# Gate stage of a PEER decoder layer: the U split moved to VectorE, one-hots built two groups ahead, gate products in two single-pass parts

## The chip, the cores and the metric

The program runs on one core of a Trainium2 chip. The metric is the device time of one execution in microseconds (us); three runs of the kernel before took 2173.11, 2176.63 and 2177.69 us, median 2176.63 us. Engines: PE is TensorE (PEld its weight loads), DVE is VectorE, ACT is ScalarE, POOL is GpSimd, SP issues DMAs.

## The reference, cut to what matters

One layer of a decoder for 512 prompt tokens and 32 sample tokens, width 1024. Its second half is PEER, a retrieval over 128 x 128 single-neuron experts:

```python
def block(xt):
    q = (xt @ w_query).astype(jnp.float32).reshape(PEER_BLOCK, PEER_HEADS, D_QUERY)
    ...
    eidx = jnp.take_along_axis(cidx, pos, axis=-1)      # 8 heads x 16 experts of each token
    g = jax.nn.softmax(top, axis=-1)
    hid = jnp.einsum("thkd,td->thk", u_tab[eidx].astype(jnp.float32), xt.astype(jnp.float32))
    a = g * jax.nn.gelu(hid, approximate=False)
    return jnp.einsum("thk,thkd->td", a, v_tab[eidx].astype(jnp.float32))
```

## The kernel before, in words

The last 384 prompt tokens are computed densely: `hp = U x` for every expert (128 tiles of 128 experts), gelu, times a gate matrix that is zero where a token did not choose the expert, times V. The first 128 prompt tokens and the 32 sample tokens are computed by gathering the chosen rows of U and V with indirect DMAs. The program is a row of blocks; inside a block each engine has its own instruction list in a fixed order, and semaphores tie the lists. The change lies in the gate stage (lines 1311 to 1522), between the query stage and the V stage.

The gate stage does three jobs at once, in six bodies (`NI` = 6):

- **Hidden tiles**, 12 to a body (`GTI` = 12). SP loads a tile of U into `uw` (512 KB, two buffers, L1008), ACT writes its rounded copy `uhi` (L1013), POOL subtracts to get the rest `ulo` (`u_split_lo`, L1015 to 1017), and PE runs 24 products of 384 columns in the rounded format `float32r` (`mm3`, L221 to 223, eight blocks of three). ACT applies gelu and stores (L1033, L1035). ACT's copy of tile m + 2 waits for the products of tile m, and SP's next load into a buffer waits for the subtraction (`u_lo`).
- **Gate groups**, 16 to a body (`N2` = 16), four tokens each. For a token DVE compares a ramp `iota` with the token's 128 slots: `oh` marks the second half of the expert index (L1426, one operand per partition), `og` marks the first half and multiplies by the gate (L1427, two operands per partition). PE multiplies them in `float32` (L1356), which the trace shows as two instructions for each product, so eight for a group. ACT evacuates the group into `gst` (L1494), which is stored every eight groups (2 MB, L1485). The slots come from `slotT`, cut into `chunkT` by a POOL copy (L1370), two cuts to a body.
- **Row dots**, 25 to a body: POOL issues an indirect DMA of 128 rows of U (`fetch_row`, L1378) into one of five buffers, DVE multiplies it with the tokens and sums (`dot`, L1436), and the buffer is fetched again once its dot is done.

What sets the order: DVE alternates one group of one-hots with one or two dots (L1447 to 1455). PE and ACT go by half tiles, with a group after three halves out of four and two after some (`interleave`, L1331). POOL's list is, for each tile, the subtraction and then two fetches (L1381 to 1392), so that a fetch stands behind a subtraction that waits for ACT. After the six bodies DVE does the last ten dots (L1459), POOL fetches the last rows and then subtracts the last two U tiles (L1400 to 1403), and PE multiplies the last four tiles. The V stage starts when all engines have left the block.

## Time and profile before

| | us |
|---|---|
| median of three runs | 2176.63 |
| the profiled execution, whole | 2182.27 |
| its span in the profile | 2180.6 |
| PE busy in the span | 1831.0 (84%) |
| DVE busy | 1431.8 (66%) |
| POOL busy | 757.7 (35%) |
| ACT busy | 735.2 (34%) |
| gate stage, DVE's first one-hot to the V stage's first DVE instruction | 553.8 (1065.66 to 1619.42) |

The busy shares are means over stages that have different limits, so the gate stage is read from its own stretch. A row of the timeline gives the start, the duration, the engine and line, what it writes and reads, and in brackets how long the engine had idled and what ended that. Consecutive instructions of an engine overlap by some hundredths of a us, so what one costs its engine is the distance from its start to the next start ("pitch" below), not its duration.

### The profile page before, as it was taken

To read this page: it belongs to the slowest core of one execution; us is meant where nothing else is said; L and a number is where in the kernel's file an instruction comes from. 1 tells how busy PE (TensorE), PEld (TensorE's weight loads), DVE (VectorE), ACT (ScalarE), POOL (GpSimd) and SP (SyncE) were. 2 spreads that over 40 slices of the span, in tenths; PEclk is the share of its full clock that TensorE was granted. 3 is DMA by queue.
4 is the path that set the end of the run, shared out by engine and by line. 5 is a ranking of instruction groups with operands and counts; after the bars stand their busy time and mean duration, and the time that the engine had idled before them with its cause. 6 is when DMAs were issued, how large, how long until landed. Compare 5 with 4: busy or idle time off the path is not lost. (4 is left out here: it accounts for less than half of the span.)

```text
span 2180.6 us, 31281 instructions
## 1 busy us (share of the span) xinstructions
PE 1831.0 (84%) x9906; PEld 1634.6 (75%) x9906; DVE 1431.8 (66%) x3217; ACT 735.2 (34%) x992; POOL 757.7 (35%) x595
## 2 busy tenths in 40 slices
PE   1787969996759999889588788888849999999995
PEld 1785957762758898889588788777848888888884
DVE  1221423331334766777798888898949999999995
ACT  3221022213233333333344444444423433333333
POOL 0000071000004343444466665656643333333330
PEclk9898955558878999999799999999979999999998
DMA  4221182214113333333487887887879999999992
GB/s 141 78 73 65 39 251 63 53 51 174 39 50 119 118 112 106 118 121 119 178 316 293 326 293 286 305 306 279 296 275 405 402 396 383 387 386 383 385 389 88
DMA packets 204392, 471.43 MB, mean 216 GB/s; under 512 B 26944, under 2 KB 109376, under 8 KB 201786
## 3 DMA queue, kind: packets, MB, share of 16 engines
q1 hardware_dynamic: 133242, 241.56, 32.1%
q0 software_dynamic: 50944, 178.96, 21.8%
q10 hardware_dynamic: 20160, 50.34, 5.8%
q8 instruction: 24, 0.39, 0.1%
q14 instruction: 22, 0.18, 0.0%
HBM read 406.95 MB, written 61.32 MB: 215 GB/s over the span
## 5 line engine op out<-in xcount | busy, mean ns | idle before, releaser
L1017 POOL TENSOR_TENSOR ulo<-uw,uhi 128x1024 fp32r<-128x1024 f32 x128 | 309.3, 2419 | 319.4 <-ACT uhi L1013 312.0
L221 PE MATMUL hp<-x2hi,uhi 128*128 128x384 f32 x1024 | 375.9, 367 | 44.8 <-POOL ulo L1017 44.8
L222 PE MATMUL hp<-x2lo,uhi 128*128 128x384 f32 x1024 | 361.4, 353 | 0.0
L223 PE MATMUL hp<-x2hi,ulo 128*128 128x384 f32 x1024 | 359.8, 351 | 0.0
L221 PE MATMUL va<-vhi,ahi 128*128 128x512 f32 x768 | 299.6, 390 | 14.2 <-DVE alo L1642 14.2
L222 PE MATMUL va<-vlo,ahi 128*128 128x512 f32 x768 | 299.5, 390 | 0.0
L223 PE MATMUL va<-vhi,alo 128*128 128x512 f32 x768 | 299.4, 390 | 0.0
L1658 POOL DMA_INDIRECT gathered<-in_v_experts,idx_row x160 | 185.5, 1159 | 323.7 <-DVEq L1613 285.8
L221 PEld LDWEIGHTS hp<-x2hi,uhi 128*128 128x128 f32 x1024 | 207.8, 203 | 49.3 <-POOL ulo L1017 47.7
L1436 DVE CUSTOM_DVE_ANT_0 gathered<-gathered,x2p 128x1024 f32<-128x1024 f32 x150 | 179.5, 1215 | 57.6 <-DMA gathered<-in_u_rows,idx_row 49.3
L1587 ACT ACTIVATE vhi<-vw 128x1024 fp32r<-128x1024 f32 x128 | 136.2, 1064 | 215.2 <-PE va L223 197.5
L222 PEld LDWEIGHTS hp<-x2lo,uhi 128*128 128x128 f32 x1024 | 206.7, 202 | 0.0
L1013 ACT ACTIVATE uhi<-uw 128x1024 fp32r<-128x1024 f32 x128 | 135.7, 1060 | 209.9 <-PE hp L223 145.7
L223 PEld LDWEIGHTS hp<-x2hi,ulo 128*128 128x128 f32 x1024 | 204.8, 200 | 0.0
L1356 PE MATMUL ggp<-og,oh 128*128 128x128 f32 x768 | 117.6, 301 | 85.0 <-DVE og L1427 76.6
L1426 DVE TENSOR_SCALAR oh<-iota,chunkT 128x128 f32<-128x128 f32 x384 | 181.2, 472 | 8.4 <-ACT x2p L1472 5.4
L1356 PEld LDWEIGHTS ggp<-og,oh 128*128 128x128 f32 x768 | 106.4, 209 | 99.0 <-DVE og L1427 87.8
L221 PEld LDWEIGHTS va<-vhi,ahi 128*128 128x128 f32 x768 | 144.7, 188 | 44.5 <-issue 14.5
L1378 POOL DMA_INDIRECT gathered<-in_u_rows,idx_row x160 | 155.4, 971 | 60.4 <-issue 28.8
L223 PEld LDWEIGHTS va<-vhi,alo 128*128 128x128 f32 x768 | 144.6, 188 | 30.2
L222 PEld LDWEIGHTS va<-vlo,ahi 128*128 128x128 f32 x768 | 144.6, 188 | 29.9
L1610 DVE SCALAR_TENSOR_TENSOR acc<-gathered,crow,acc 128x1024 f32<-128x1024 f32 x128 | 164.2, 1283 | 0.4 <-DMA gathered<-in_v_experts,idx_row 0.4
(286 smaller groups left out, 3458.0 us busy)
## 6 DMA issues: line engine op xcount, KB each, us to landing
uw<-in_u_experts SPq DMA_DIRECT2D x128, 512.0 KB
vw<-in_v_experts SPq DMA_DIRECT2D x128, 512.0 KB
hidden_values<-gelu_out ACTq DMA_DIRECT2D x128, 192.0 KB
gate_matrix<-gst ACTq DMA_DIRECT2D x12, 2048.0 KB, 12.6
hd<-hidden_values SPq DMA_DIRECT2D x32, 768.0 KB
gt<-gate_matrix SPq DMA_DIRECT2D x32, 768.0 KB
pw<-in_w_qk SPq DMA_DIRECT2D x16, 512.0 KB, 4.4
qw<-in_w_query SPq DMA_DIRECT2D x16, 512.0 KB, 4.0
```

Source lines behind the costliest of these rows:

```text
L221: nc.tensor.matmul(out, a_hi, b_hi, start=first, stop=False)
L222: nc.tensor.matmul(out, a_hi, b_lo, start=False, stop=False)
L223: return nc.tensor.matmul(out, a_lo, b_hi, start=False, stop=last)
L1013: nc.scalar.activation(uhi[:, i], uw[:, i], ACT.Copy).then_inc(u_hi, 1)
L1017: nc.gpsimd.tensor_tensor(ulo[:, i], uw[:, i], uhi[:, i].bitcast(F32), ALU.subtract).then_inc(u_lo, 1)
L1356: last = nc.tensor.matmul(gp[i % 2][:, k], oh[:, i % 2, k], og[:, i % 2, k], start=True, stop=True)
L1378: nc.gpsimd.indirect_dma_start(gb[:, b], None, u_table, bass.IndirectOffsetOnAxis(ap=idx_row[:, slot, b:b + 1], axis=0)).then_inc(gathered ...
L1426: nc.vector.tensor_scalar(oh[:, i % 2, k], iota[:], col(1), None, ALU.is_equal)
L1436: nc.vector.tensor_tensor_reduce(out=gb[:, b], in0=gb[:, b], in1=x2p[:, b // SG], scale=1.0, scalar=0.0, op0=ALU.mult, op1=ALU.add, accum_ ...
L1587: nc.scalar.activation(vhi[:, c], vw[:, c], ACT.Copy).then_inc(s["vhi"], 1)
L1610: nc.vector.scalar_tensor_tensor(acc0[:], gb[:, c], crow[:, q, c:c + 1], acc0[:], ALU.mult, ALU.add).then_inc(s["s0"], 1)
L1658: nc.gpsimd.indirect_dma_start(gb[:, b], None, v_table, bass.IndirectOffsetOnAxis(ap=idx_row[:, slot, b:b + 1], axis=0)).then_inc(gathered ...
```

## The change

Four things change in the gate stage, and nothing outside it.

1. The subtraction that makes `ulo` moves from POOL's list to DVE's, one at the start of each tile (L1455 to 1457 of the changed kernel), and the last two to the head of DVE's closing dots.
2. DVE builds two groups of one-hots before the loop and stays two ahead (`AHEAD` = 2), in a ring of four buffers (`RING` = 4) where there were two; its loop goes by tiles, and its last body is written out apart.
3. The one-hots are written in `float32r`. The gate is split once, ahead of the loop, into a rounded part (`ghi`, an ACT copy) and a rest (a POOL subtraction); there are two `og` for a token, and two products that accumulate, each one pass.
4. The cut of the next body's first half moves two tiles earlier in POOL's list; cuts have four rows of slots instead of three.

```diff
@@ -1309,10 +1309,12 @@
         gathered = [sem(f"gathered{b}") for b in range(ROW)]
         u_table, v_table = A["u_rows"], A["v_experts"].rearrange("n p d -> (n p) d")
         with ExitStack() as st:
-            slotT = sb(st, "slotT", [P, 3, TD])
-            chunkT = sb(st, "chunkT", [P, 2, 3, CH])
-            oh = sb(st, "oh", [P, 2, 4, P])
-            og = sb(st, "og", [P, 2, 4, P])
+            slotT = sb(st, "slotT", [P, 4, TD])
+            chunkT = sb(st, "chunkT", [P, 2, 4, CH])
+            RING, AHEAD = 4, 2
+            ghi = sb(st, "ghi", [P, TD], F32R)
+            oh = sb(st, "oh", [P, RING, 4, P], F32R)
+            og = sb(st, "og", [P, RING, 4, 2, P], F32R)
             gst = sb(st, "gst", [P, 2, NK, CH])
             hrow = sb(st, "hrow", [P, ROW, ROW])
             x2p = ps(st, "x2p", [P, 2, D])
@@ -1320,6 +1322,8 @@
             tp = gp[0][:].rearrange("p a n -> p (a n)")[:, :TD]
             names = ("tr", "trev", "cut", "oh", "mm", "ev", "part", "x2p", "tab", "idx", "dot", "hrow", "act")
             s = {n: sem("g_" + n) for n in names}
+            s["ghi"], s["glo"] = norm_sems["split_hi"], norm_sems["split_lo"]
+            ghi_base, glo_base = norm_ends["split_hi"], norm_ends["split_lo"]
             stored = [sem(f"g_stored{u}") for u in range(2)]
             block = st.enter_context(nc.Block())
             GR = CH // 4
@@ -1347,13 +1351,14 @@
                     for t in range(TDT):
                         last = nc.tensor.transpose(tp[:, t * P:(t + 1) * P], src[:, t + 1], ident[:])
                     last.then_inc(s["tr"], 1)
-                pe.sem_inc(s["mm"], 2)
+                pe.sem_inc(s["mm"], RING)
                 with pe.Fori(0, NI) as j:
                     def group(i):
                         pe.wait_ge(s["oh"], j * N2 + i + 1)
                         pe.wait_ge(s["ev"], j * N2 + i + 1)
                         for k in range(4):
-                            last = nc.tensor.matmul(gp[i % 2][:, k], oh[:, i % 2, k], og[:, i % 2, k], start=True, stop=True)
+                            nc.tensor.matmul(gp[i % 2][:, k], oh[:, i % RING, k], og[:, i % RING, k, 0], start=True, stop=False)
+                            last = nc.tensor.matmul(gp[i % 2][:, k], oh[:, i % RING, k], og[:, i % RING, k, 1], start=False, stop=True)
                         last.then_inc(s["mm"], 1)
 
                     interleave(lambda i, part: hidden_product(pe, G0 + GTI * j + i, i % 2, (part,)), group)
@@ -1362,7 +1367,12 @@
 
             @block.gpsimd
             def _(pool):
+                pool.wait_ge(s["ghi"], ghi_base + 1)
                 pool.wait_ge(s["trev"], 3)
+                nc.gpsimd.tensor_tensor(slotT[:, 3], slotT[:, 2], ghi[:].bitcast(F32), ALU.subtract).then_inc(s["glo"], 1)
+                pool.wait_ge(s["glo"], glo_base + 1)
+                nc.gpsimd.tensor_copy(slotT[:, 2], ghi[:].bitcast(F32)).then_inc(s["glo"], 1)
+                pool.wait_ge(s["glo"], glo_base + 2)
 
                 def cut(j, u):
 
@@ -1383,9 +1393,8 @@
                     for i in range(GTI):
                         if i == 1:
                             cut(j, 1)
-                        if i == GTI // 2 + 2 and not last:
+                        if i == GTI // 2 and not last:
                             cut(j + 1, 0)
-                        u_split_lo(pool, G0 + GTI * j + i + 2, i % 2)
                         while at < RJ * ROW * (i + 1) // GTI:
                             q, b = divmod(at, ROW)
                             fetch_row(RJ * j + q + 1, (q + 1) % RJ, b)
@@ -1399,8 +1408,6 @@
                 turn(NI - 1, True)
                 for b in range(ROW):
                     fetch_row(SR - 1, 1, b)
-                for e in range(GX - 2):
-                    u_split_lo(pool, NK - GX + e + 2, e % 2)
 
             @block.vector
             def _(dve):
@@ -1423,8 +1430,9 @@
                     dve.wait_ge(s["mm"], j * N2 + i + 1)
                     for k in range(4):
                         col = lambda q: chunkT[:, u, q, 4 * r + k:4 * r + k + 1]
-                        nc.vector.tensor_scalar(oh[:, i % 2, k], iota[:], col(1), None, ALU.is_equal)
-                        last = nc.vector.tensor_scalar(og[:, i % 2, k], iota[:], col(0), col(2), ALU.is_equal, ALU.mult)
+                        nc.vector.tensor_scalar(oh[:, i % RING, k], iota[:], col(1), None, ALU.is_equal)
+                        nc.vector.tensor_scalar(og[:, i % RING, k, 0], iota[:], col(0), col(2), ALU.is_equal, ALU.mult)
+                        last = nc.vector.tensor_scalar(og[:, i % RING, k, 1], iota[:], col(0), col(3), ALU.is_equal, ALU.mult)
                     last.then_inc(s["oh"], 1)
                     if r == GR - 1:
                         dve.wait_ge(s["oh"], j * N2 + i + 1)
@@ -1444,15 +1452,33 @@
                     nc.vector.tensor_copy(hid[:, bass.ds(RJ * j, RJ)], hrow[:]).then_inc(s["hrow"], 1)
                     dve.wait_ge(s["hrow"], j + 1)
 
-                with dve.Fori(0, NI) as j:
-                    at = 0
-                    for i in range(N2):
-                        build_one_hots(j, i)
-                        while at < RJ * ROW * (i + 1) // N2:
+                def split_lo(m, i):
+                    dve.wait_ge(u_hi, m + 1)
+                    nc.vector.tensor_tensor(ulo[:, i], uw[:, i], uhi[:, i].bitcast(F32), ALU.subtract).then_inc(u_lo, 1)
+
+                def turn(j, last):
+                    at, built = 0, AHEAD
+                    for i in range(GTI):
+                        split_lo(G0 + GTI * j + i + 2, i % 2)
+                        while built < N2 * (i + 1) // GTI + AHEAD:
+                            if built < N2:
+                                build_one_hots(j, built)
+                            elif not last:
+                                build_one_hots(j + 1, built - N2)
+                            built += 1
+                        while at < RJ * ROW * (i + 1) // GTI:
                             q, b = divmod(at, ROW)
                             dot(RJ * j + q, q, b)
                             at += 1
                     keep(j)
+
+                for i in range(AHEAD):
+                    build_one_hots(0, i)
+                with dve.Fori(0, NI - 1) as j:
+                    turn(j, False)
+                turn(NI - 1, True)
+                for e in range(GX - 2):
+                    split_lo(NK - GX + e + 2, e % 2)
                 for q in range(2):
                     for b in range(ROW):
                         dve.wait_ge(gathered[b], 16 * (SR - 2 + q) + 16)
@@ -1466,6 +1492,8 @@
             def _(act):
                 for i in range(3):
                     act.wait_ge(s["tr"], i + 1)
+                    if i == 2:
+                        nc.scalar.activation(ghi[:], tp, ACT.Copy).then_inc(s["ghi"], 1)
                     nc.scalar.activation(slotT[:, i], tp, ACT.Copy).then_inc(s["trev"], 1)
                 act.wait_ge(x2r_spread, 16 * SG)
                 for t in range(2):
@@ -1490,7 +1518,7 @@
                             store(j, 0)
                         if r == 0:
                             act.wait_ge(stored[u], 16 * j + 16)
-                        act.wait_ge(s["mm"], j * N2 + i + 3)
+                        act.wait_ge(s["mm"], j * N2 + i + RING + 1)
                         nc.scalar.activation(gst[:, u, :, 4 * r:4 * r + 4].rearrange("p i t -> p t i"), gp[i % 2][:],
                                              ACT.Copy).then_inc(s["ev"], 1)
```

How instructions move. On DVE, in the loop, the rows before, where dots (L1436) and one-hots alternate (`gathered` is the fetched buffer, `hrow` the sums, `idx_row` the next indices):

```order
L1426 TENSOR_SCALAR oh<-iota,chunkT 128x128
L1427 TENSOR_SCALAR og<-iota,chunkT 128x128
L1436 ISA gathered,hrow<-gathered,x2p 128x1024
L1436 ISA hrow 128x1
L1439 ISA
L1439 COPY idx_row<-eidx 128x5
```

and the rows of the changed kernel at the turn from one tile to the next:

```order
L1444 ISA gathered,hrow<-gathered,x2p 128x1024
L1444 ISA hrow 128x1
L1456 REGISTER_ALU
L1457 TENSOR_TENSOR ulo<-uw,uhi 128x1024
L1430 REGISTER_ALU
L1433 TENSOR_SCALAR oh<-iota,chunkT 128x128
L1434 TENSOR_SCALAR og<-iota,chunkT 128x128
L1435 TENSOR_SCALAR og<-iota,chunkT 128x128
```

Each tile now begins with a subtraction that waits for ACT's `uhi` (the register row ahead of it sets that wait), and the builds and dots of the tile stand behind it.

On POOL, the end of the written-out last body and the end of the stage, before:

```order
L1378 DMA gathered<-in_u_rows,idx_row 128x1024 x2
L1017 TENSOR_TENSOR ulo<-uw,uhi 128x1024
L1378 DMA gathered<-in_u_rows,idx_row 128x1024 x2
L1017 TENSOR_TENSOR ulo<-uw,uhi 128x1024
L1378 DMA gathered<-in_u_rows,idx_row 128x1024 x8
L1017 TENSOR_TENSOR ulo<-uw,uhi 128x1024 x2
L1311 UNCONDITIONAL_BRANCH
```

and in the changed kernel:

```order
L1406 REGISTER_ALU
L1406 COMPARE_AND_BRANCH
L1388 DMA gathered<-in_u_rows,idx_row 128x1024 x2
L1380 COPY chunkT<-slotT 128x128
L1388 DMA gathered<-in_u_rows,idx_row 128x1024 x28
L1311 UNCONDITIONAL_BRANCH
```

The subtractions are gone from the list; fetches follow each other with one cut between, and the last eight fetches no longer have two subtractions behind them.

On DVE, the end of the last body, before:

```order
L1439 ISA
L1439 COPY idx_row<-eidx 128x5
L1443 ISA
L1444 ISA
L1444 COPY hid<-hrow 128x25
L1447 REGISTER_ALU
L1447 COMPARE_AND_BRANCH
L1459 ISA gathered,hid<-gathered,x2p 128x1024
L1459 ISA hid 128x1
```

and in the changed kernel:

```order
L1444 ISA gathered,hrow<-gathered,x2p 128x1024
L1444 ISA hrow 128x1
L1447 COPY idx_row<-eidx 128x5
L1452 COPY hid<-hrow 128x25
L1457 TENSOR_TENSOR ulo<-uw,uhi 128x1024 x2
L1485 ISA gathered,hid<-gathered,x2p 128x1024
L1485 ISA hid 128x1
```

The last two subtractions stand ahead of the ten closing dots (now L1485).

## Rows read from the trace of the kernel before

**Rows 1.** Busy us of each engine (instructions), in the six bodies and in the closing stretch

```profile
core 0: us, PE busy (x) PEld busy (x) DVE busy (x) ACT busy (x) POOL busy (x), PEclk, DMA share, GB/s
1065.70:1581.20 515.50, 430.51 (x2476) 416.19 (x2475) 454.72 (x1104) 219.75 (x243) 319.01 (x231) 0.92 0.82 298
1581.20:1619.40 38.20, 20.70 (x107) 20.05 (x105) 12.62 (x21) 6.99 (x10) 16.59 (x14) 0.78 0.64 245
```

**Rows 2.** Groups by line, DVE in the six bodies: count | busy us, mean ns | idle before

```profile
L1426 DVE TENSOR_SCALAR oh<-iota,chunkT 128x128 f32<-128x128 f32 x384 | 181.2, 472 | 8.4 <-ACT x2p L1472 5.4 <-DVE hid L1444 3.0
L1436 DVE CUSTOM_DVE_ANT_0 gathered<-gathered,x2p 128x1024 f32<-128x1024 f32 x150 | 179.5, 1215 | 57.6 <-DMA gathered<-in_u_rows,idx_row 49.3 <-issue 5.4 <-DVE og L1427 2.8
L1427 DVE TENSOR_SCALAR og<-iota,chunkT 128x128 f32<-128x128 f32 x384 | 156.8, 409 | 0.0
```

**Rows 3.** Timeline (start us, us), a one-hot beside POOL's subtraction

```profile
1249.88 2.34 POOL L1017 TENSOR_TENSOR ulo<-uw,uhi 128x1024 fp32r<-128x1024 f32 x1 [2.50 <-ACT uhi L1013]
1250.08 2.22 DVE L1426 TENSOR_SCALAR oh<-iota,chunkT 128x128 f32<-128x128 f32 x1
```

**Rows 4.** Timeline of DVE, a dot, a group of one-hots and the next dot

```profile
1253.83 1.21 DVE L1436 CUSTOM_DVE_ANT_0 gathered<-gathered,x2p 128x1024 f32<-128x1024 f32 x1
1254.96 0.28 DVE L1426 TENSOR_SCALAR oh<-iota,chunkT 128x128 f32<-128x128 f32 x1
1255.16 0.34 DVE L1427 TENSOR_SCALAR og<-iota,chunkT 128x128 f32<-128x128 f32 x1
1255.42 0.28 DVE L1426 TENSOR_SCALAR oh<-iota,chunkT 128x128 f32<-128x128 f32 x1
...
1256.77 1.22 DVE L1436 CUSTOM_DVE_ANT_0 gathered<-gathered,x2p 128x1024 f32<-128x1024 f32 x1
```

**Rows 5.** Timeline of DVE, the first one-hot of the stage and the last body's closing copy

```profile
1065.66 0.29 DVE L1426 TENSOR_SCALAR oh<-iota,chunkT 128x128 f32<-128x128 f32 x1 [5.35 <-ACT x2p L1472]
...
1581.03 0.16 DVE L1444 COPY hid<-hrow 128x25 f32 x1
```

**Rows 6.** Timeline of DVE in the V stage, a subtraction of 1024 elements and what follows it

```profile
1630.96 1.22 DVE L1637 TENSOR_TENSOR vlo<-vw,vhi 128x1024 fp32r<-128x1024 f32 x1
1632.10 1.28 DVE L1610 SCALAR_TENSOR_TENSOR acc<-gathered,crow,acc 128x1024 f32<-128x1024 f32 x1
```

**Rows 7.** Timeline of PE: weight-bound products, slow and fast hidden products, a gate group

```profile
486.65 1.08 PE L879 MATMUL sS<-qkT,qd 128*128 128x32 f32 x8
...
1256.47 0.52 PE L223 MATMUL hp<-x2hi,ulo 128*128 128x384 f32 x1
1256.80 0.52 PE L221 MATMUL hp<-x2hi,uhi 128*128 128x384 f32 x1
...
1259.22 0.33 PE L223 MATMUL hp<-x2hi,ulo 128*128 128x384 f32 x1
1259.39 1.05 PE L1356 MATMUL ggp<-og,oh 128*128 128x128 f32 x8
```

**Rows 8.** Timeline, a U load and a row fetch from issue to use

```profile
1238.37 0.96 POOL L1378 DMA_INDIRECT gathered<-in_u_rows,idx_row  x1
1238.42 0.33 SPq L1008 DMA_DIRECT2D uw<-in_u_experts  x1
...
1248.74 1.06 ACT L1013 ACTIVATE uhi<-uw 128x1024 fp32r<-128x1024 f32 x1 [2.69 <-DMA uw<-in_u_experts]
1248.93 1.22 DVE L1436 CUSTOM_DVE_ANT_0 gathered<-gathered,x2p 128x1024 f32<-128x1024 f32 x1 [5.59 <-DMA gathered<-in_u_rows,idx_row]
```

**Rows 9.** Timeline, the end of the gate stage

```profile
1603.09 4.68 POOL L1017 TENSOR_TENSOR ulo<-uw,uhi 128x1024 fp32r<-128x1024 f32 x2
...
1605.50 0.69 PE L221 MATMUL hp<-x2hi,uhi 128*128 128x384 f32 x1 [14.60 <-POOL ulo L1017]
...
1617.87 0.32 DVE L1463 TENSOR_TENSOR coef<-hid,sgate 128x160 f32<-128x160 f32 x1 [9.35 <-ACT hid L1506]
1619.42 0.94 DVE L1597 COPY idx_row<-eidx 128x20 uint32<-128x20 uint32 x1 [1.23 <-PEq L1311]
```

## The prediction

> **What bounds the kernel now.** I read the gate stage alone. The split into stretches comes first [rows 1]: in the six bodies, 515.5 us, DVE is busy 454.7 us, PE 430.5, POOL 319, ACT 220, and the DMAs carry 0.82 of what they can. No engine is full by this count, so I look at what DVE's time consists of, because its list alternates one-hots and dots and nearly all others wait for one of them.
>
> A group of one-hots undisturbed takes 1.81 us, from 1254.96 to the dot at 1256.77 [rows 4]; in it an `oh` costs 0.20 and an `og` 0.26 to the next start. A dot costs 1.13 us, from 1253.83 to 1254.96. I use 1.81, 0.195, 0.257 and 1.14. A body has 16 groups (29.0) and 25 dots (28.5). Index copies, the closing copy and the waits for DVE's own results are some 2.0: the waits are 3.0 and 2.8 us over the stage [rows 2], and the copies about 1 us to a body (estimate from the 0.16 us copy [rows 5] and five smaller ones). Together 59.5 us to a body, 357 for six.
>
> Two things stand on top. First, one-hots are held up while POOL subtracts: the `oh` at 1250.08 takes 2.22 us and ends as POOL's subtraction ends [rows 3]. The means carry it all: `oh` 472 ns against 0.28 undisturbed, `og` 409 against 0.34 [rows 2, 4], 384 of each, so 74 + 26 = 100 us. Second, DVE idles 57.6 us before dots, 49.3 of it for fetched rows [rows 2]. Now 357 + 100 + 58 = 515, which is the stretch of 515.5 us. **DVE is the bound of the bodies**: 59.5 us of work, 16.7 of being held up and 9.6 of idling in 86 us.
>
> The end of the stage is another matter. From DVE's closing copy at 1581.03 to the V stage at 1619.42 [rows 5, 9] 38.2 us pass, in which DVE is busy 12.6 [rows 1]. POOL subtracts the last two tiles only at 1603.09, behind its fetches, which wait for dots; PE has idled 14.6 us when it starts on them at 1605.50, and the coefficient instruction follows at 1617.87 [rows 9].
>
> **The change, part by part.** All durations are of the profiled execution (2182.3 us, 5.6 above the median of the three runs).
>
> *The subtraction on DVE.* The nearest row is the V stage's subtraction of the same shape and types: 1.14 us from 1630.96 to 1632.10 [rows 6]. Twelve to a body: +13.7. The 16.7 us of being held up go with POOL's subtraction.
>
> *The second `og`.* 64 to a body. It is the same instruction with another column, but writes `float32r`, as the other one-hots now do; the trace has no one-hot that does. Below, I take the price of the cheaper `oh`, 0.195 us, for all three one-hots of a token; above, every one-hot loses a gear: half of its 128 elements more at 1.14 us / 1024 [rows 6] is +0.07 each. I take the rows as they are, since the subtraction with a `float32r` result [rows 6] costs about what a dot over 1024 elements costs [rows 4]. A group becomes 4 x (0.195 + 2 x 0.257) = 2.84 us, a body's groups 45.4.
>
> *DVE's new body.* 45.4 + 28.5 + 2.0 + 13.7 = 89.6 us of work, 537.7 for six. That is a floor however well the rest goes, and it lies 22.2 above the 515.5 of now.
>
> *Idling of DVE in the new order.* The fetch that the dot at 1248.93 waited for was issued at 1238.37 [rows 8], 10.6 us earlier, and POOL had issued it late, because subtractions stand between fetches. Now POOL has only fetches and cuts; a buffer comes round every five dots, 18 us, so a landing of 10.6 us fits. The subtraction waits for `uhi`: a tile lasts 7.5 us, the buffer is freed two tiles ahead, and 14.9 us hold the subtraction 1.14, the load 10.3 (issued 1238.42, ACT started 1248.74) and ACT's copy 1.06 [rows 8]. That leaves 2.4 us. I put 8 us in all for idling, some 0.1 us a tile (estimate), bounds 0 and 30.
>
> *The gate product.* Eight instructions to a group before and after. Before, the eight end after 1.05 us [rows 7]. A one-pass product of 128 columns could cost a third of the hidden product's 0.17 us for 384 columns (1259.22 to 1259.39), 0.06; but eight products with 128 columns of weights and only 32 moving take 1.08 us [rows 7] although they stream a quarter, so loading the weights bounds them. I take the latter: the eight divide 1.08 us less the tail of the last one, so some 0.115 each, 0.92 a group, nothing gained. PE then has 12 x 24 x 0.175 + 16 x 0.92 = 65 us of work in a body of 90, so neither value reaches the path. That one-hots stand ready two groups ahead spares PE waits, but what is late next is DVE itself.
>
> *The end of the stage.* DVE leaves the loop with the last two subtractions next in line. The second needs the load that was asked for by the subtraction in the last tile, some 4.5 us before: 10.3 + 1.06 us after that, so 7 us into the stretch, and 8 when done. PE's last products (4.2 us a tile) and gelu are through at about 13. Ten dots follow: five to about 14, and the last five, fetched after these, to about 20; gelu and the coefficients add 3. So 23 us against 38.2, **-15**; bounds 18 (loads land in half the time) and 30.
>
> *The rest.* Ahead of the loop the rounded gate, the rest and a copy come before the first cut: about 2.5 us on POOL and ACT, of which DVE, which today waits for ACT's `x2p` until 1065.66 [rows 5], feels some 0.7. The two groups built ahead are part of the 96. SP's loads wait for DVE's subtraction instead of POOL's and move no byte more.
>
> Sum: 0.7 + 22.2 + 8 - 15 = **+16**. From 2182.3 that is 2198; in the terms of the median, **2193 us**.
>
> **The rivals.**
>
> *A: as above.* Own range 2177 (no idling, an end of 18 us) to 2215.
>
> *B, faster: one-hots in the new format are cheaper than today's.* The place is DVE's one-hots, 192 to a body at a mean of 0.237 us. At 0.195 each they take 37.4, a body 81.6 and six 490: 0.7 - 25.9 + 8 - 15 = -32, 2145 us. It decides from a mean of 0.219 us, where the sum is -4.4. For it speaks only that the shape is small, so that most of the price is not data; against it that operand and compare are the same. The Trainium skill ("VectorE: DVE Perf Modes", section "The TRN2 errata — SBUF-src ops pay a fixed extra latency per instruction") prices an instruction from and to SBUF at 58 cycles and the elements over the gear, which would be an estimate of 0.127 us here, a body of about 69 us and a time near 2070; the `oh` of rows 4 costs 0.195 and the `og` 0.257, so by that rule today's one-hots come out too cheap as well, and it gets little of the chance.
>
> *C, slower yet: the subtraction waits at the head of DVE's list.* POOL could afford to wait for ACT; on DVE the builds and dots queue behind, and through the one-hots PE. The slack is 2.4 us a tile for a load of 10.3 us. It is gone when a load takes 12.7 us, or when PE falls behind a tile of 7.5 us: hidden products at the lower clock are 0.33 us apart (1256.47 to 1256.80 [rows 7]), 24 of them 7.9 us, so a body at the lower clock decides it too. Half a us for each of 72 tiles is +36: 2229 us.
>
> *D: the gear is lost.* +0.07 x 192 = 13 us to a body, +77: 2270 us.
>
> *E: no change.* The end's gain eats the loop's loss: A with idling under 2 us and an end under 18. It is A's lower edge.
>
> **How the numbers follow.** A measurement of this kernel can tell 0.2% (4.4 us) from no change. Chances: A 0.61 (0.14 of it within 0.2%, at its lower edge), C 0.20, B 0.12, D 0.07. Faster: B and a hundredth of A, 0.13. Same: 0.14. Slower: 0.73. The range leaves out B and D (0.19): from A's edge, 2176, to C at about 0.7 us a tile, 2243.
>
> **What would show it.** In the profile after: no one-hot near 2 us; DVE busy over 0.95 of the bodies; a body of 90 to 92 us; `ulo` at 1.2 us on DVE line 1457; gate products in eights of about 1.1 us; PE idling for `og` as before; nearly no idling of dots for fetches; 18 to 30 us from the closing copy to the V stage. A body under 86 us, or one-hots with a mean pitch under 0.22, would make it wrong towards B; an idle sum before `ulo` on DVE over 20 us points to C.

## The result, and the profile after

| | before | after |
|---|---|---|
| median, us (lowest to highest of 4 runs) | 2176.36 (2173.11 to 2177.69) | 2210.46 (2209.22 to 2216.05) |
| ratio, 95% interval | 1 | 1.0164 [1.0143, 1.0185] |
| the profiled execution, whole | 2182.27 | 2216.05 |
| its span | 2180.6 | 2214.5 |
| first one-hot to closing copy of the sixth body | 515.4 | 555.6 |
| closing copy to the V stage | 38.4 | 26.6 |

34 us slower: the forecast had the sign, and the time lies in its range, but the loss is twice the +16 of the sum. The profiled executions lie 5.9 and 5.6 us above these medians, so the spans, 33.9 apart, can be compared as they are.

Busy time by engine of after, in the six bodies (columns as in [rows 1]):

```profile
1069.50:1625.30 555.80, 457.63 (x2512) 441.50 (x2512) 532.85 (x1560) 224.32 (x247) 157.71 (x165) 0.88 0.78 279
```

DVE is busy 0.96 of the bodies, as the floor of the forecast wanted it. 555.8 less 532.9 leaves 23 us in which it is not, and the question is which. The groups of lines on DVE in the same stretch, which answer to [rows 2]:

```profile
L1444 DVE CUSTOM_DVE_ANT_0 gathered<-gathered,x2p 128x1024 f32<-128x1024 f32 x150 | 176.9, 1210 | 2.7 <-DVE og L1435 2.7
L1435 DVE TENSOR_SCALAR og<-iota,chunkT 128x128 fp32r<-128x128 f32 x384 | 137.6, 358 | 0.0
L1434 DVE TENSOR_SCALAR og<-iota,chunkT 128x128 fp32r<-128x128 f32 x384 | 130.0, 339 | 0.0
L1433 DVE TENSOR_SCALAR oh<-iota,chunkT 128x128 fp32r<-128x128 f32 x384 | 107.2, 279 | 5.7 <-POOL chunkT L1380 5.7
L1457 DVE TENSOR_TENSOR ulo<-uw,uhi 128x1024 fp32r<-128x1024 f32 x72 | 87.5, 1215 | 19.9 <-issue 19.5 <-DVE hid L1452 0.2 <-ACT uhi L1013 0.2
```

No one-hot is held up any more (`oh` 279 ns against 472), no dot waits for a fetched row, and the subtraction at the head of each tile's list waits for `uhi` 0.2 us in all. What is left is 19.5 us before `ulo` that the view puts down to "issue". They are four gaps, one for each time DVE jumps back to the head of its loop. Timeline of after, ACT and DVE at the second jump, and DVE at the one turn without a jump, where the loop is left for the sixth body that is written out:

```profile
1257.46 1.06 ACT L1013 ACTIVATE uhi<-uw 128x1024 fp32r<-128x1024 f32 x1 [0.68 <-ACT gelu_out L1033]
1259.46 0.18 DVE L1452 COPY hid<-hrow 128x25 f32 x1
1265.09 1.23 DVE L1457 TENSOR_TENSOR ulo<-uw,uhi 128x1024 fp32r<-128x1024 f32 x1 [5.45 <-issue]
...
1541.53 0.18 DVE L1452 COPY hid<-hrow 128x25 f32 x1
1541.92 1.23 DVE L1457 TENSOR_TENSOR ulo<-uw,uhi 128x1024 fp32r<-128x1024 f32 x1 [0.21 <-DVE hid L1452]
```

The `uhi` that the subtraction needs was done at 1258.52, before the closing copy, so nothing of the data is late. The other three gaps are 5.48, 3.92 and 4.68 us; in the kernel before, five jumps cost 3.0 us together ("DVE hid" in [rows 2]). Another row changed too: the DMA queue q14 carries instructions. The view of DMA queues (packets, MB, share), first of before and then of after, each from its first one-hot to its sixth closing copy, and last of after from 1259.64 to 1265.09, which is the gap at the second jump:

```profile
q14 instruction: 5, 0.04, 0.0%
```

```profile
q14 instruction: 28, 0.23, 0.1%
```

```profile
q14 instruction: 1, 0.01, 0.4%
```

Each of the four gaps holds one such packet; in before, none lies at any of the five jumps. In the compiled lists DVE's loop, from its head to its jump, has 216 instructions before and 304 after.

The prices were those of the forecast. Timeline of after, a group of one-hots on DVE (against [rows 4]) and a gate group on PE (against [rows 7]):

```profile
1171.43 0.28 DVE L1433 TENSOR_SCALAR oh<-iota,chunkT 128x128 fp32r<-128x128 f32 x1
1171.62 0.34 DVE L1434 TENSOR_SCALAR og<-iota,chunkT 128x128 fp32r<-128x128 f32 x1
1171.88 0.34 DVE L1435 TENSOR_SCALAR og<-iota,chunkT 128x128 fp32r<-128x128 f32 x1
1172.14 0.28 DVE L1433 TENSOR_SCALAR oh<-iota,chunkT 128x128 fp32r<-128x128 f32 x1
...
1174.26 1.22 DVE L1444 CUSTOM_DVE_ANT_0 gathered<-gathered,x2p 128x1024 f32<-128x1024 f32 x1
...
1187.57 0.22 PE L1360 MATMUL ggp<-og,oh 128*128 128x128 f32 x1
1187.63 0.28 PE L1361 MATMUL ggp<-og,oh 128*128 128x128 f32 x1
1187.74 0.27 PE L1360 MATMUL ggp<-og,oh 128*128 128x128 f32 x1
...
1188.41 0.39 PE L221 MATMUL hp<-x2hi,uhi 128*128 128x384 f32 x1
```

A group takes 2.83 us (forecast 2.84). The eight single-pass products take 0.84 us, 0.11 apart, although each moves a third of the columns of a hidden product at 0.175: per column they are nearly twice as dear, and the group costs about what the forecast took for it (0.92).

The end of the stage in after, timeline of SP, ACT and DVE (against [rows 9]):

```profile
1621.67 0.34 SPq L1008 DMA_DIRECT2D uw<-in_u_experts  x1
...
1632.82 1.06 ACT L1013 ACTIVATE uhi<-uw 128x1024 fp32r<-128x1024 f32 x1 [3.11 <-DMA uw<-in_u_experts]
...
1633.91 1.23 DVE L1457 TENSOR_TENSOR ulo<-uw,uhi 128x1024 fp32r<-128x1024 f32 x1 [5.54 <-ACT uhi L1013]
...
1646.14 1.22 DVE L1485 CUSTOM_DVE_ANT_0 gathered<-gathered,x2p 128x1024 f32<-128x1024 f32 x1 [1.33 <-DMA gathered<-in_u_rows,idx_row]
...
1651.66 0.94 DVE L1625 COPY idx_row<-eidx 128x20 uint32<-128x20 uint32 x1 [0.43 <-PEq L1311]
```

The last load is asked for at 1621.67 and its tile is copied 11.15 us later; the last subtraction therefore starts 8.8 us into the stretch. Ten dots stand behind it: the first five follow without a pause, four of the last five wait for fetched rows (3.4 us together; one is shown), and the tenth ends at 1650.5.

### The profile page after: what moved, and what is told of

Its sections match the earlier page's. It is cut to its first block and busy times, and to the rows that moved or that the text cites. A ratio compares the mean times of both kernels' runs of the same rounds, so it can differ in the third digit from the quotient of the medians.

```text
span 2214.5 us, 31640 instructions
## 1 busy us (share of the span) xinstructions
PE 1858.5 (84%) x9906; PEld 1657.6 (75%) x9906; DVE 1514.0 (68%) x3675; ACT 736.6 (33%) x993; POOL 586.3 (26%) x523
## 3 DMA queue, kind: packets, MB, share of 16 engines
q0 software_dynamic: 50944, 178.96, 22.2%
## 5 line engine op out<-in xcount | busy, mean ns | idle before, releaser
L221 PE MATMUL hp<-x2hi,uhi 128*128 128x384 f32 x1024 | 383.0, 374 | 56.6 <-POOL ulo L1017 31.4
L222 PE MATMUL hp<-x2lo,uhi 128*128 128x384 f32 x1024 | 370.6, 362 | 0.0
L223 PE MATMUL hp<-x2hi,ulo 128*128 128x384 f32 x1024 | 368.2, 360 | 0.0
L221 PEld LDWEIGHTS hp<-x2hi,uhi 128*128 128x128 f32 x1024 | 214.5, 209 | 63.6 <-POOL ulo L1017 33.7
L222 PEld LDWEIGHTS hp<-x2lo,uhi 128*128 128x128 f32 x1024 | 213.7, 209 | 0.0
L223 PEld LDWEIGHTS hp<-x2hi,ulo 128*128 128x128 f32 x1024 | 212.0, 207 | 0.0
L1017 POOL TENSOR_TENSOR ulo<-uw,uhi 128x1024 fp32r<-128x1024 f32 x54 | 131.0, 2432 | 174.5 <-ACT uhi L1013 174.5
L1665 DVE TENSOR_TENSOR vlo<-vw,vhi 128x1024 fp32r<-128x1024 f32 x128 | 156.2, 1220 | 10.5 <-ACT vhi L1615 9.8
L1360 PE MATMUL ggp<-og,oh 128*128 128x128 f32 x384 | 98.6, 290 | 74.8 <-DVE og L1435 74.8
L1522 ACT ACTIVATE gst<-ggp 128x512 f32<-128x512 f32 x96 | 106.9, 1125 | 119.2 <-PE ggp L1361 119.1
```

Source lines behind the costliest of these rows:

```text
L221: nc.tensor.matmul(out, a_hi, b_hi, start=first, stop=False)
L222: nc.tensor.matmul(out, a_hi, b_lo, start=False, stop=False)
L223: return nc.tensor.matmul(out, a_lo, b_hi, start=False, stop=last)
L1017: nc.gpsimd.tensor_tensor(ulo[:, i], uw[:, i], uhi[:, i].bitcast(F32), ALU.subtract).then_inc(u_lo, 1)
L1522: nc.scalar.activation(gst[:, u, :, 4 * r:4 * r + 4].rearrange("p i t -> p t i"), gp[i % 2][:], ACT.Copy).then_inc(s["ev"], 1)
L1665: nc.vector.tensor_tensor(vlo[:, c], vw[:, c], vhi[:, c].bitcast(F32), ALU.subtract).then_inc(s["vlo"], 1)
```

## The experiments

Ten kernels ran. The theory after the result: of the 34 us lost, some 18 are the price of jumping back (the branch at the end of a loop's turn) in a loop that has become long; the rest is what the second `og` costs DVE's list, less what split and one-hots ahead save. Rivals: the gaps belong to the turn of the body (a load, a buffer, the new format), or the split at the head of the list is what costs. Times are medians, in us; each ratio is against runs of the kernel before on the same chip.

| run | edit | us | ratio, 95% interval |
|---|---|---|---|
| e1_unrolled | change, DVE's bodies written out | 2192.35 | 1.0062 [1.0042, 1.0082] |
| e2_before_two_bodies | before, two bodies to a jump | 2178.51 | 0.9991 [0.9973, 1.0010] |
| e4_one_og | change with one float32 `og` | 2106.53 | 0.9675 [0.9647, 0.9702] |
| e5_one_og_unrolled | e4, bodies written out | 2106.52 | 0.9666 [0.9641, 0.9691] |
| e9_padded | e4 with 64 idle writes a body | 2131.82 | 0.9785 [0.9752, 0.9817] |
| e6_rounded_only | change without the rest's product | 2105.78 | 0.9674 [0.9642, 0.9707] |
| e3_split_on_pool | change, split on POOL | 2315.32 | 1.0627 [1.0592, 1.0662] |
| e7_ahead_only | before, one-hots built ahead | 2207.07 | 1.0135 [1.0099, 1.0172] |
| e8_split_only | before, split on DVE | 2259.11 | 1.0365 [1.0330, 1.0399] |
| e10_split_last | e4, split at a tile's end | 2114.62 | 0.9720 [0.9698, 0.9743] |

### The jump back

**No jump.**

```diff
-                with dve.Fori(0, NI - 1) as j:
-                    turn(j, False)
-                turn(NI - 1, True)
+                for j in range(NI):
+                    turn(j, j == NI - 1)
```

> The changed kernel with VectorE's six bodies written out one after the other, so that VectorE jumps back nowhere in the gate stage; the same instructions in the same order otherwise. Theory (the 19.5 us that VectorE idles for nothing the profile shows, before the first subtraction of a body, are the price of the four jumps back, with a body of about 330 instructions to be fetched again): the four gaps go, 15 to 20 us less than the changed kernel, 2190 to 2196 us. Rival (the gaps belong to the turn of the body, to a late load, a late SBUF buffer or another engine's list, and not to the jump): they stay, 2208 to 2213 us.

Measured 2192.35, 18 below the changed kernel (22 by the ratios, 1.0164 and 1.0062). The six bodies of this run, busy time by engine:

```profile
1067.70:1603.80 536.10, 454.07 (x2515) 437.32 (x2514) 532.70 (x1560) 224.68 (x247) 158.58 (x165) 0.90 0.81 291
```

DVE's busy time is that of after (532.7), and the stretch is 19.7 us shorter, with 3.4 us left in which DVE is not busy. The gaps went with the jumps. The instructions of the six bodies are fetched here as well, once and in a row (16 packets on q14), and that costs nothing to be seen.

**The same jump in the kernel before.** Its own instructions in its own order, only half as many jumps over twice the distance (216 instructions become 430).

```diff
-                with dve.Fori(0, NI) as j:
+                with dve.Fori(0, NI // 2) as jj:
+                    for half in range(2):
+                        j = 2 * jj + half
...
```

> The kernel before with VectorE's loop made of two bodies to one jump back (three turns of about 430 instructions in place of six of about 214); the same instructions in the same order otherwise. Theory (a loop of more instructions than VectorE's code memory keeps must be fetched again at each jump back): the two jumps back that are left now cost 4 to 5.5 us each where each cost about 0.6, so 5 to 10 us slower than the kernel before, unless the gap is hidden under other waits. Rival (length of the loop plays no part): within 2 us of the kernel before.

Measured 2178.51, no change: the rival's number. But the trace shows the theory's gaps. Timeline of DVE in this run at a jump and at the next turn, which is inside the loop, then a group of lines in the six bodies:

```profile
1237.03 0.23 DVE L1444 COPY hid<-hrow 128x25 f32 x1
1241.96 0.29 DVE L1426 TENSOR_SCALAR oh<-iota,chunkT 128x128 f32<-128x128 f32 x1 [4.70 <-issue]
...
1323.38 0.18 DVE L1444 COPY hid<-hrow 128x25 f32 x1
1323.81 0.39 DVE L1426 TENSOR_SCALAR oh<-iota,chunkT 128x128 f32<-128x128 f32 x1 [0.24 <-DVE hid L1444]
```

```profile
L1426 DVE TENSOR_SCALAR oh<-iota,chunkT 128x128 f32<-128x128 f32 x384 | 169.0, 440 | 15.9 <-issue 9.8 <-ACT x2p L1474 5.4 <-DVE hid L1444 0.7
```

Two gaps, 4.70 and 5.06 us, at the two jumps and nowhere else. They are 9.8 us together, yet the bodies take 514.3 us against 515.5, because `oh` is busy 12.2 us less than in [rows 2]. A reason would be that DVE, while it stands still, cannot be held up by POOL's subtraction; no run tests this. So length makes the jump dear in the kernel before too, and there the price is covered.

**Length alone.** Two kernels with one `og`, so with 240 instructions in the loop, and one of these with 64 writes that nobody reads, which make it 304 again.

```diff
-                        nc.vector.tensor_scalar(og[:, i % RING, k, 0], iota[:], col(0), col(2), ALU.is_equal, ALU.mult)
-                        last = nc.vector.tensor_scalar(og[:, i % RING, k, 1], iota[:], col(0), col(3), ALU.is_equal, ALU.mult)
+                        last = nc.vector.tensor_scalar(og[:, i % RING, k], iota[:], col(0), col(2), ALU.is_equal, ALU.mult)
...
+                        nc.vector.memset(pad[:, i % RING, k:k + 1], 0.0)
```

The first three lines (with `oh` and `og` in float32, one product, and no rounding of the gates) are e4_one_og; the last line on top of them is e9_padded; e5 is e4 with the bodies written out.

> The changed kernel with the gate product as in the kernel before: float32 one-hots, one og a token and one float32 product; U is still split on VectorE and one-hots are still built two groups ahead in a ring of four. Theory (in the changed kernel VectorE's list is the bound, and its second og costs 64 x 0.257 = 16.4 us a body): VectorE's work falls to 73 us a body, and then TensorE (71.8 us busy a body now) and the DMAs (0.82 of 86, 70 us) are nearly as long, so a body of 75 to 82 us in place of 92.6, 65 to 105 us less than the changed kernel, 2105 to 2145 us, faster than both. Of it 0 to 20 us are idling at the jump back, since the body still has about 266 instructions. Rival (the ring, the order or the split itself holds the stage up): not under 2176 us.

> The kernel with one float32 og, U split on VectorE and one-hots built ahead, with VectorE's six bodies written out as well. Theory (jumps back of a long body cost 4 to 5.5 us each where VectorE is the bound): 5 to 20 us less than its twin with the loop. Rival (a body of some 266 instructions jumps back for next to nothing, or TensorE or the DMAs now hide it): within 3 us of the twin.

> The kernel with one float32 og, split on VectorE and one-hots built ahead, with 64 writes of one column a body put into VectorE's list where the second og of the changed kernel stood, so that its loop has 304 instructions again in place of 240; nobody reads them. Theory (the length of the loop alone makes the jump back dear): the gaps before the first subtraction of a body come back, four of 4 to 5.5 us, 16 to 22 us in all, put down to nothing that the profile shows; with the 64 writes at about 0.06 us, 23 us over the stage, 2140 to 2152 us. Rival (the gaps came with the second og or the float32r one-hots): no such gap, only the writes' own time, 2120 to 2133 us.

Measured 2106.53, 2106.52 and 2131.82. e4 lies where its theory put it. It and its written-out twin agree, the rival's outcome: at 240 instructions the jump costs nothing that shows in the time. Timeline of DVE at the second jump, first of e4 and then of e9:

```profile
1221.49 0.18 DVE L1442 COPY hid<-hrow 128x25 f32 x1
1222.17 1.23 DVE L1447 TENSOR_TENSOR ulo<-uw,uhi 128x1024 fp32r<-128x1024 f32 x1 [0.49 <-DVE hid L1442]
```

```profile
1232.42 0.18 DVE L1444 COPY hid<-hrow 128x25 f32 x1
1238.40 1.23 DVE L1449 TENSOR_TENSOR ulo<-uw,uhi 128x1024 fp32r<-128x1024 f32 x1 [5.79 <-issue]
```

e9's four gaps are 6.43, 5.79, 5.93 and 5.82 us, 24.0 in all against 2.0 in e4; its instruction queue carries 28 packets in the bodies, e4's 7. The view puts the first and third, 6.43 and 5.93, down to `uhi`, but the `uhi` that these subtractions need was done at 1148.37 and 1310.06, before the closing copies at 1150.45 and 1312.46. So the gaps came back with nothing added but the writes. My expectation for e9 missed its size, and its median even falls among the rival's numbers (its four runs spread from 2122.58 to 2138.79): I put the writes at 23 us, and they cost about 4. Timeline of DVE in e9:

```profile
1144.04 0.27 DVE L1425 TENSOR_SCALAR oh<-iota,chunkT 128x128 f32<-128x128 f32 x1
1144.24 0.34 DVE L1427 TENSOR_SCALAR og<-iota,chunkT 128x128 f32<-128x128 f32 x1
1144.25 0.06 DVE L1426 MEMSET pad<- 128x1 f32 x1
1144.49 0.28 DVE L1425 TENSOR_SCALAR oh<-iota,chunkT 128x128 f32<-128x128 f32 x1
```

From one `oh` to the next it is 0.45 us here and 0.46 without the write in [rows 4]; over the six bodies DVE's busy time is 438.9 us against 434.9 in e4, some 4 us for 384 writes. So the gaps, 22.0 us more, are most of the 25.3 us between the medians.

By length: loops of 216 and 240 instructions jump back for 0.5 to 0.6 us, those of 280 (e3 below), 304 and 430 for 3.9 to 6.4. All 14 gaps of after, e2, e3 and e9 hold a packet of q14, and from the start of that packet to DVE's next instruction it is 1.9 to 2.1 us every time, however long the gap; in e4 no packet comes between 1124 and 1457 us, in which all four of its jumps are made. So DVE waits for instructions. The Trainium skill ("Runtime: NRT & Kernel Launch", section "Instruction fetch mechanics") says that an engine's instruction memory is refilled in blocks of 256 instructions, in sequence, and that a taken branch to a target outside the window it holds forces a fetch that the engine waits for. The traces agree in kind: gaps at jumps alone, none in written-out code, and a packet in each gap. By that figure the window, which the page gives as two blocks, is 512 instructions, and a loop of 280 would fit into it from most starting points; these runs show that it pays. The packets here are of 8192 bytes, which at the page's 16 KiB for 256 instructions makes 128 each; two of them, 256, would lie between the 240 that pay 0.5 us and the 280 that pay 4. That is an estimate from the page's figure, and no run varied the block. The page gives no price; here it is 4 to 6 us.

### Second `og` and gate products

e4 is also the test of the second `og`: 104 us below the changed kernel, and 72 us below the kernel before (2178.93 in the same runs). Its six bodies, then those of e6, in which the gate matrix lacks the rests of the gates, and two groups of lines on DVE in e4:

```profile
1067.70:1519.40 451.70, 412.50 (x2532) 397.25 (x2531) 435.00 (x1176) 224.51 (x248) 165.99 (x165) 0.99 0.93 345
```

```profile
1067.50:1514.40 446.90, 385.02 (x2138) 369.21 (x2137) 434.95 (x1176) 221.27 (x248) 165.06 (x165) 0.95 0.94 348
```

```profile
L1434 DVE CUSTOM_DVE_ANT_0 gathered<-gathered,x2p 128x1024 f32<-128x1024 f32 x150 | 178.0, 1218 | 8.4 <-DMA gathered<-in_u_rows,idx_row 5.5 <-DVE og L1425 2.7
L1447 DVE TENSOR_TENSOR ulo<-uw,uhi 128x1024 fp32r<-128x1024 f32 x72 | 88.0, 1222 | 8.0 <-ACT uhi L1013 5.7 <-DVE hid L1442 2.2
```

```diff
-                            nc.tensor.matmul(gp[i % 2][:, k], oh[:, i % RING, k], og[:, i % RING, k, 0], start=True, stop=False)
-                            last = nc.tensor.matmul(gp[i % 2][:, k], oh[:, i % RING, k], og[:, i % RING, k, 1], start=False, stop=True)
+                            last = nc.tensor.matmul(gp[i % 2][:, k], oh[:, i % RING, k], og[:, i % RING, k, 0], start=True, stop=True)
...
```

> The changed kernel without the second og and without its product: the gate matrix is made from the rounded gates alone, and the rest of each gate is left out of it. VectorE's list is then that of the kernel with one float32 og, while the four products of a group are float32r products of about 0.115 us in place of float32 products of about 0.26 us, 9 us of TensorE's work less a body. Theory (VectorE's list is the bound, and what TensorE gains on gate products reaches nobody): within 8 us of the kernel with one float32 og, 2098 to 2114 us. Rival (at 76 us a body TensorE is as much the bound as VectorE): 15 to 55 us less than it, 2050 to 2092 us.

Measured 2105.78, as e4. From the changed kernel to e4, DVE's busy time falls by 97.9 us: the second `og` is 384 x 0.257 = 98.7 us of DVE's list. The bodies are 104.1 shorter, but in that is also what the shorter loop saves at its jumps (19.5 us against 2.0). Between e1 and e4, neither of which has a dear jump, the medians differ by 85.8 us. So some 86 of the 98 us reach the time; the rest goes into waits that DVE has in e4 and hardly in e1, 5.5 us for fetched rows and 5.7 for `uhi`. e6 has the same list on DVE and 27 us less on PE than e4, and the time does not follow. So PE's gate products, made faster or not, are off the path, and the second product was paid for on the engine that is the bound. In e4 DVE is busy 0.96 of the stretch, the DMAs 0.93 and PE 0.91; of these, DVE is still the longest.

### Split and one-hots ahead, each alone

```diff
                     for i in range(GTI):
-                        split_lo(G0 + GTI * j + i + 2, i % 2)
...
+                        u_split_lo(pool, G0 + GTI * j + i + 2, i % 2)
```

This edit (a line of DVE's list back to POOL's) on the change is e3, on e4 it is e7. e8 is e4 with `RING, AHEAD = 2, 0` and the split at the end of a tile's list; e10 has the split there and keeps `RING, AHEAD = 4, 2`.

> The changed kernel with U split on GpSimd again; the two float32r og, the two gate products and the one-hots built ahead stay. Theory (the split on VectorE is the good part of the change: 13.7 us of list a body buy off the 16.7 us by which GpSimd's subtractions hold up one-hots, and the waits for fetches that GpSimd then issues late): 82 us leave VectorE's list, about 100 us of held-up one-hots come back, and 12 us at the end of the stage, where GpSimd subtracts the last tiles behind its fetches; 2225 to 2270 us, slower than the changed kernel. Rival (the split on VectorE is what costs): the 82 us are won, 2130 to 2190 us.

> One part of the change alone on the kernel before: one-hots (float32, one og) in a ring of four, built two groups ahead; U is split on GpSimd. Theory (VectorE is the bound, and its one-hots are held up by GpSimd's subtractions wherever they stand; that TensorE finds them ready sooner is worth nothing): within 8 us of the kernel before, 2169 to 2185 us. Rival (TensorE's waits for one-hots, some 77 us over the stage, are on the path): 20 us or more below it.

> The other part alone on the kernel before: U split on VectorE, the split at the end of each tile's list, with one-hots (float32, one og) in a ring of two and not built ahead. Theory (the split is nearly all that the two parts together gain): VectorE's list 73 us a body, 2106 to 2135 us. Rival (without one-hots built ahead the split stands between one-hots and TensorE, and each tile waits for the other engine in turn): 2145 us or more.

> The kernel with one float32 og, split on VectorE and one-hots built two groups ahead in a ring of four, with the split moved from the head of a tile's list to its end, where the kernel with the split alone had it. Theory (the one-hots built ahead are what let the split wait at little cost on VectorE, because TensorE then has work while VectorE waits for the rounded half): within 15 us of the kernel with the split at the head, 2095 to 2121 us. Rival (the place in the list cost the kernel with the split alone its time): 2150 us or more, the idling before the split over 50 us in place of 12.

Measured 2315.32, 2207.07, 2259.11 and 2114.62. Only e10 came out as its theory said. e3 is slower than its theory said, e7 is slower than before, which neither side had said, and e8 is on its rival's side by far. **Alone, the one-hots built ahead cost 29 us and the split costs 81; together, in e4, they gain 72.**

In e7 the subtractions of POOL hold up more one-hots. Groups of lines on DVE in e7's six bodies, then the waits of POOL (us, times, longest) in before and in e7:

```profile
L1427 DVE TENSOR_SCALAR oh<-iota,chunkT 128x128 f32<-128x128 f32 x384 | 254.4, 662 | 7.3 <-ACT x2p L1488 5.0 <-DVE hid L1445 2.0 <-PE ggp L1357 0.2
L1428 DVE TENSOR_SCALAR og<-iota,chunkT 128x128 f32<-128x128 f32 x384 | 176.5, 461 | 0.0
```

```profile
POOL ulo L1017 <- ACT uhi L1013: 139.1, 64, 7.1
```

```profile
POOL ulo L1017 <- ACT uhi L1013: 6.4, 3, 3.4
```

Undisturbed, both kinds take 384 x (0.28 + 0.34) = 238 us [rows 4]; in e7 they take 430.9, so the hold-up is 193 us where it was 100. Idling before dots fell from 57.6 us [rows 2] to 5.0, but DVE pays more than that in its one-hots. In before, POOL's subtraction waited for ACT and fell anywhere in DVE's list; in e7 it hardly waits for ACT any more and follows POOL's fetches, which follow dots, so that it starts when DVE turns from dots to one-hots (argued from these rows; no run set its start alone). e3 shows the same with three one-hots a token, in its groups of lines on DVE in the six bodies:

```profile
L1436 DVE TENSOR_SCALAR oh<-iota,chunkT 128x128 fp32r<-128x128 f32 x384 | 282.4, 735 | 22.1 <-issue 16.2 <-POOL chunkT L1380 5.7 <-DVE hid L1455 0.2
L1437 DVE TENSOR_SCALAR og<-iota,chunkT 128x128 fp32r<-128x128 f32 x384 | 174.2, 454 | 0.0
L1438 DVE TENSOR_SCALAR og<-iota,chunkT 128x128 fp32r<-128x128 f32 x384 | 135.7, 353 | 0.0
```

Together 592.3 us against 374.8 in after, 217 of hold-up where I had put 100. Its "issue" of 16.2 us are four jumps of a loop of 280 instructions.

In e8 DVE and PE wait for each other in turn. The subtraction's group of lines on DVE in e8's six bodies, then in e10's:

```profile
L1447 DVE TENSOR_TENSOR ulo<-uw,uhi 128x1024 fp32r<-128x1024 f32 x72 | 88.2, 1225 | 152.6 <-ACT uhi L1013 152.6
```

```profile
L1447 DVE TENSOR_TENSOR ulo<-uw,uhi 128x1024 fp32r<-128x1024 f32 x72 | 88.0, 1222 | 7.9 <-ACT uhi L1013 7.9
```

And one such turn in e8, timeline of PE, ACT and DVE:

```profile
1279.77 1.27 PE L1357 MATMUL ggp<-og,oh 128*128 128x128 f32 x8 [2.63 <-DVE og L1425]
...
1284.62 0.49 ACT L1033 ACTIVATE gelu_out<-hp 128x384 f32<-128x384 f32 x1 [2.46 <-PE hp L223]
1285.71 1.06 ACT L1013 ACTIVATE uhi<-uw 128x1024 fp32r<-128x1024 f32 x1 [0.60 <-ACT gelu_out L1033]
...
1286.81 1.23 DVE L1447 TENSOR_TENSOR ulo<-uw,uhi 128x1024 fp32r<-128x1024 f32 x1 [4.81 <-ACT uhi L1013]
1287.95 0.28 DVE L1424 TENSOR_SCALAR oh<-iota,chunkT 128x128 f32<-128x128 f32 x1
```

PE waits 2.63 us for one-hots, then does its gate group and hidden products; ACT's gelu and rounded copy come behind these; DVE waits 4.81 us for that copy and only then builds the one-hots that PE needs next. After its wait PE also runs at the lower clock for a while: from 1281.2 to 1284.0 the granted clock is 0.50 (1.2 GHz), from 1284.3 to 1286.0 it is 1.00. One-hots two groups ahead break this circle: e10, with the split in the same place, waits 7.9 us in place of 152.6. So the place in the list is not what cost e8 its time. e10 is 8 us slower than e4 (10 by the ratios).

## Why the prediction was right in sign and wrong in size

| term of the sum | forecast, us | measured, us |
|---|---|---|
| start of the stage | +0.7 | +0.4, and 3.5 of drift ahead of the stage |
| work of the six bodies (floor) | +22.2 | +20.1 (532.9 busy + 2.7 for own results, less 515.5) |
| idling of DVE in the new order | +8 (0 to 30) | +19.9, of which 19.5 at four jumps |
| end of the stage | -15 (-20 to -8) | -11.8 |
| V stage to the end | 0 | +1.6 |
| sum | +16 | +33.9 |

**The step that failed is "Idling of DVE in the new order".** Its 8 us stood for a tenth of a us a tile on late fetches and late `uhi`. These were smaller than that: nothing for fetched rows, 0.2 us for `uhi`. In their place stood a price that is no wait for data: four jumps back in a loop of 304 instructions. I had counted the 3.0 us at the jumps of before [rows 2] among the waits for DVE's own results, and taken the jump for as cheap in a longer loop. The measured term lies inside the bounds of 0 and 30, but by a cause that they did not hold; that it lies there is luck. Without the jumps (e1) the kernel is 13.4 us slower than before in the same runs, near the forecast's +16, with 532.7 us of busy DVE and 3.4 us of idling in the bodies.

The drift of 3.5 us ahead of the stage is not the change's: over the twelve profiled runs the first one-hot falls anywhere from 1065.30 to 1069.74 us, in no order of the edits. One range of the prediction does not follow from its terms: with them A runs from 2179 to 2221 us, not from 2177 to 2215. The measured time lies inside either.

**The end of the stage** was mis-sized by 3 us. The second subtraction started 8.8 us into the stretch where 7 had been said, because the load was asked for 3.4 us ahead of the closing copy and not 4.5, and its tile was copied after 11.15 us where 10.3 was taken. The last dots waited 3.4 us for fetched rows, and from the tenth dot to the V stage it took 1.2 us where 3 had been put: +1.9, +3.4 and -1.8.

**Right:** the pitches of one-hots and subtraction and the group of 2.84 us; one-hots neither faster nor slower in the new format, 0.20 and 0.26 us in either (rivals B and D are out); the hold-ups and the fetch waits of the bodies gone; the gate products near the price taken from the weight-bound row, 0.84 us a group for 0.92, and e6 shows that a cheaper one is worth nothing to the time. The rule of the Trainium skill that the prediction weighed ("VectorE: DVE Perf Modes", section "The TRN2 errata — SBUF-src ops pay a fixed extra latency per instruction", an estimate of 0.127 us for a one-hot) was not borne out by any run: the pitches are 0.20 and 0.26 us in all.

Rival C did not occur in the changed kernel, but its mechanism is real: it is e8, where it costs 152.6 us, and what decides it is not the 2.4 us of slack of a load but whether PE has one-hots in hand. My sign for C, over 20 us of idling before `ulo`, was badly chosen: 19.9 us stood there in the bodies from the jumps, and the 7.4 more at the end of the stage are waits for `uhi` that the sum had under another term. The rival that was missing is the change's own half: split and one-hots ahead without the second `og` are worth -72 us (by the profiles 64 in the bodies and 13 at the end of the stage), and **e4_one_og beats both kernels, by 3.3% the one before and by 4.7% the changed one.**

## What to carry to other kernels

Count the instructions of an engine's loop when an edit lengthens it: here 240 jumped back for 0.5 us and 280 for 4, paid at each turn, and it shows as "issue" before the loop's first instruction, or (twice in e9) under a wait that was over before; written out, the same list paid nothing. Price each part of a change on the engine that is the bound: splitting the gate product spared PE what PE did not need and put 98 us into DVE's list, of which some 86 reached the time. Parts of a change can be worth the opposite together of what each is alone (+29 and +81, then -72), so one part alone is no price for it.

## What the runs showed that was not expected

- A jump back has a price by the length of its loop (216 and 240 instructions: 0.5 to 0.6 us; 280, 304, 430: 3.9 to 6.4 us), with an instruction packet 1.9 to 2.1 us before DVE goes on, and it can be hidden: in e2 9.8 us of gaps moved the time by nothing.
- A write of one column on DVE (0.06 us long) between two one-hots of 0.2 to 0.26 us pitch ran almost wholly beside the one after it: 384 of them cost 4 us.
- POOL's subtraction takes 2.34 to 2.53 us in before, e3 and e7, and DVE's one-hots pay for the meeting: 193 us in e7 and 217 in e3, up to 3.2 us for one of 0.28. How much they pay depends on where the two lists meet: it rose by 93 us with an edit that left the subtraction itself as it was.
